# Three instead of two of the eight experts taken in two token groups, at other places in the order

**Profile.** The page is one execution under the profiler, slowest core; times in us unless marked ns, Lnnn a source line. Parts: engine busy times, 40 slices in busy tenths (PEclk is TensorE's granted clock), DMA queues, the critical chain, the costliest instruction groups (busy, mean ns, idle before and its releaser), DMA issues.

```text
span 1358.5 us, 26119 instructions
## 1 busy us (share of the span) xinstructions
PE 1316.6 (97%) x11966; PEld 732.7 (54%) x11966; DVE 318.3 (23%) x543; ACT 296.4 (22%) x562; POOL 74.2 (5%) x124
## 2 busy tenths in 40 slices
PE   7999999999999998999999999999999889999998
PEld 4886788887787543445355333444354333353545
DVE  2565544443465311001011001001010010010012
ACT  3545444442544210111001110110101001101010
POOL 2041000000112110000000000000000000000000
PEclk9999999999999998999999999999999999999999
DMA  9324465518135497998999999999999999999993
GB/s 364 130 80 185 151 249 189 186 62 309 48 117 198 178 417 305 418 368 351 414 384 419 411 422 407 422 419 421 410 418 422 412 420 422 409 420 423 418 424 150
DMA packets 76132, 433.74 MB, mean 319 GB/s; under 512 B 5940, under 2 KB 10740, under 8 KB 66932
## 3 DMA queue, kind: packets, MB, share of 16 engines
q1 hardware_dynamic: 73476, 423.11, 77.0%
q0 software_dynamic: 2544, 8.93, 1.8%
HBM read 427.15 MB, written 4.86 MB: 318 GB/s over the span
## 4 chain that ended last, share of the span: by engine, by line
PE 84%; DMA 6%; DVE 3%; SPq 2%; ACT 2%; POOL 1%; issue 1%; DVEq 0%; ACTq 0%
PE ps L1214 28%; PE ps L1243 16%; PE ps L1208 6%; PE ps L798 4%; PE ps L922 4%; DMA wmem<-in_w_exp_gate_dram 3%; PE ps L1050 3%; PE ps L1052 3%; PE ps L1051 3%; DMA wmem<-in_w_exp_down_dram 2%; PE ps L1238 2%; PE ps L1227 2%; SPq L707 2%; PE ps L1076 1%; PE ps L1074 1%; PE ps L1075 1%
## 5 line engine op out<-in xcount | busy, mean ns | idle before, releaser
L1214 PE MATMUL ps<-wmem,stage 128*32 128x448 f32 x1728 | 220.2, 544 | 0.8 <-DVE stage L2378 0.6
L1216 PE MATMUL ps<-wmem,stage 128*32 128x448 f32 x576 | 220.1, 544 | 0.0
L1214 PE MATMUL ps<-wmem,vbuf 128*32 128x448 f32 x1728 | 217.6, 539 | 0.0
L1216 PE MATMUL ps<-wmem,vbuf 128*32 128x448 f32 x576 | 217.5, 539 | 0.0
L1243 PE MATMUL ps<-wmem,qkT 128*32 128x256 f32 x2052 | 150.8, 379 | 0.0
L1245 PE MATMUL ps<-wmem,qkT 128*32 128x256 f32 x684 | 150.6, 379 | 0.0
L1214 PEld LDWEIGHTS ps<-wmem,stage 128*32 128x32 f32 x1728 | 73.0, 111 | 142.1 <-issue 138.9
L2396 DVE TENSOR_TENSOR hT<-ps,hT 96x448 f32<-96x448 f32 (+1 forms) x44 | 24.8, 613 | 521.7 <-PE ps L1216 417.2
L1214 PEld LDWEIGHTS ps<-wmem,vbuf 128*32 128x32 f32 x1728 | 70.9, 110 | 140.9 <-issue 140.2
L1243 PEld LDWEIGHTS ps<-wmem,qkT 128*32 128x32 f32 x2052 | 83.2, 110 | 62.9 <-issue 6.0
L2187 DVE TENSOR_TENSOR unit_rounded<-wmem,unit_rounded 128x1024 fp32r<-128x1024 f32 (+1 forms) x72 | 76.9, 1131 | 29.4 <-ACT unit_rounded L1567 28.9
(11 more groups left out here) (295 smaller groups left out, 1894.8 us busy)
## 6 DMA issues: line engine op xcount, KB each, us to landing
wmem<-in_w_exp_gate_dram SPq DMA_DIRECT2D x64, 1792.0 KB, 31.0
wmem<-in_w_exp_up_dram SPq DMA_DIRECT2D x64, 1792.0 KB, 29.9
wmem<-in_w_exp_down_dram SPq DMA_DIRECT2D x32, 2048.0 KB, 29.9
wmem<-in_w_exp_down_dram SPq DMA_DIRECT2D x32, 1536.0 KB, 29.3
wmem<-in_w_in_dram SPq DMA_DIRECT2D x4, 3072.0 KB, 17.2
wmem<-in_w_ff_up_dram SPq DMA_DIRECT2D x5, 2048.0 KB, 9.8
wmem<-in_w_ff_gate_dram SPq DMA_DIRECT2D x5, 2048.0 KB, 8.5
wmem<-in_w_ff_down_dram SPq DMA_DIRECT2D x5, 2048.0 KB, 8.6
```

The lines of the kernel that those rows point to most:

```text
L1214: pe.matmul(o[g * GROUP:(g + 1) * GROUP, :], xe[q % 2][:, k, g * GROUP:(g + 1) * GROUP], w[:, at:at + CH], start=(k == 0), stop=(k == KD - ...
L1216: mm = pe.matmul(o[MANY:P, :], xe[q % 2][:, k, i * GROUP:(i + 1) * GROUP], w[:, beside:beside + CH], start=(k == 0), stop=(k == KD - 1), s ...
```

**Timings so far.**

- median of three runs: 1359.78 us
- the profiled execution's own time: 1360.27 us
- its span: 1358.5 us
- TensorE busy (matmul): 1316.6 us, 97%
- VectorE, ScalarE, GpSimd busy: 318.3, 296.4, 74.2 us
- read from HBM: 427.15 MB
- chain that ended last: PE 84%, DMA 6%, DVE 3%, SPq 2%, ACT 2%

**Reference program.**

```python
def moe_swiglu(h, w_router, w_gate, w_up, w_down):       # 256 tokens, width 1024, hidden 3584, float32
    t = h.reshape(-1, D)
    logits = (t @ w_router).astype(jnp.float32)
    top_val, top_idx = lax.top_k(logits, TOP_K)           # TOP_K = 2 of N_EXPERTS = 8
    top_w = jax.nn.softmax(top_val, axis=-1)
    gates = jnp.sum(jax.nn.one_hot(top_idx, N_EXPERTS) * top_w[..., None], axis=1)
    y = jnp.zeros_like(t)
    for e in range(N_EXPERTS):
        y = y + gates[:, e:e + 1] * ((silu(t @ w_gate[e]) * (t @ w_up[e])) @ w_down[e])
    return y
```

**Patch.** Three experts, those with the fewest tokens, are taken in two groups; they stand second, fourth and seventh. The router finds a third smallest count, the test for the other path uses that third count, the three are sorted by number, and the tables are closed up three times instead of twice.

```diff
-SMALL = [2, 5]
+SMALL = [1, 3, 6]
 BIG = [q for q in range(E) if q not in SMALL]
...
-R_MASK, R_COUNT, R_DIFF, R_ALL = (9, 19), 28, 30, 43
+R_MASK, R_COUNT, R_DIFF, R_ALL = (9, 19), 30, 32, 49
...
-                for i, less in ((0, less_one), (1, less_two)):
+                for i, less in ((0, less_one), (1, less_two), (2, less_three)):
                     n = E - 1 - i
                     here, after = last[:, :, 0:n], last[:, :, 1:n + 1]
                     done(pool.tensor_tensor(less, after, here, ALU.subtract))
...
                 for j, q in enumerate(BIG):
-                    ins = pool.tensor_copy(placed[:, :, q:q + 1], less_two[:, :, j:j + 1])
+                    ins = pool.tensor_copy(placed[:, :, q:q + 1], less_three[:, :, j:j + 1])
                 done(ins)
...
-                dve.tensor_tensor(ends[:, 0:1], few_rev[:, 0:1], few_rev[:, 1:2], ALU.min).then_inc(r_dve, 1)
-                routed[0] += 1
-                done(dve.tensor_tensor(ends[:, 1:2], few_rev[:, 0:1], few_rev[:, 1:2], ALU.max))
...
+                done(dve.tensor_tensor(pair[:, 0:1], few_rev[:, 0:1], few_rev[:, 1:2], ALU.min))
+                done(dve.tensor_tensor(pair[:, 1:2], few_rev[:, 0:1], few_rev[:, 1:2], ALU.max))
+                done(dve.tensor_tensor(ends[:, 0:1], pair[:, 0:1], few_rev[:, 2:3], ALU.min))
+                done(dve.tensor_tensor(ends[:, 2:3], pair[:, 1:2], few_rev[:, 2:3], ALU.max))
+                done(dve.tensor_tensor(pair[:, 2:3], pair[:, 1:2], few_rev[:, 2:3], ALU.min))
+                done(dve.tensor_tensor(ends[:, 1:2], pair[:, 0:1], pair[:, 2:3], ALU.max))
...
-                done(dve.tensor_scalar(spare[:, 0:1], fewest[:, 1:2], -1.0, KEY0 + P - 4 * FEW + 0.5, ALU.mult, ALU.add))
+                done(dve.scalar_tensor_tensor(out=key[:, 2, :], in0=key[:, 1, :], scalar=fewest[:, 1:2], in1=key[:, 1, :],
+                                              op0=ALU.is_lt, op1=ALU.mult))
+                done(dve.tensor_reduce(fewest[:, 2:3], key[:, 2, 1:E], AX.X, ALU.max))
+                done(dve.tensor_scalar(spare[:, 0:1], fewest[:, 2:3], -1.0, KEY0 + P - 4 * FEW + 0.5, ALU.mult, ALU.add))
```

More of the change, by code:

```diff
@@ L302, in trunk @@
         most = sb("most", [P, 1])
-        key = sb("key", [P, 2, E])
+        key = sb("key", [P, 3, E])
         cmax = sb("cmax", [P, 1], I32)
@@ L375, in trunk @@
         slots_at, first_at, second_at, gates_at = [placed[:, 2 * i:2 * i + 2, :] for i in range(4)]
-        less_one, less_two, weighed = table(72, 9, E - 1), table(135, 9, E - 2), table(72, 9, E)
-        is_few, behind, rev_few = table(189, 2, E), table(205, 2, E), table(221, 2, E)
-        few_rev, fewest, ends, spare = (table(237 + 2 * i, 2) for i in range(4))
+        less_one, less_two, less_three = table(72, 9, E - 1), table(135, 9, E - 2), table(72, 9, E - 3)
+        weighed, rev_few = table(72, 9, E), table(72, 3, E)
+        is_few, behind = table(189, 3, E), table(213, 3, E)
+        few_rev, fewest, ends, spare, pair = (table(237 + 3 * i, 3) for i in range(5))
         hh_r = vbuf_r[:].rearrange("p a b c -> p a (b c)")
@@ L2282, in share_gates @@
                 rev = con[:, C_REV:C_REV + E]
-                done(dve.tensor_tensor(is_few, key[:], fewest.unsqueeze(2).broadcast_to([P, 2, E]), ALU.is_equal))
-                done(dve.tensor_tensor(rev_few, is_few, rev.unsqueeze(1).broadcast_to([P, 2, E]), ALU.mult))
+                done(dve.tensor_tensor(is_few, key[:], fewest.unsqueeze(2).broadcast_to([P, 3, E]), ALU.is_equal))
+                done(dve.tensor_tensor(rev_few, is_few, rev.unsqueeze(1).broadcast_to([P, 3, E]), ALU.mult))
                 done(dve.tensor_reduce(few_rev, rev_few, AX.X, ALU.max))
-                dve.tensor_tensor(ends[:, 0:1], few_rev[:, 0:1], few_rev[:, 1:2], ALU.min).then_inc(r_dve, 1)
-                routed[0] += 1
-                done(dve.tensor_tensor(ends[:, 1:2], few_rev[:, 0:1], few_rev[:, 1:2], ALU.max))
-                done(dve.tensor_tensor(behind, rev.unsqueeze(1).broadcast_to([P, 2, E]), ends.unsqueeze(2).broadcast_to([P, 2, E]),
+                done(dve.tensor_tensor(pair[:, 0:1], few_rev[:, 0:1], few_rev[:, 1:2], ALU.min))
[4 more added lines that the diff above has]
+                done(dve.tensor_tensor(ends[:, 1:2], pair[:, 0:1], pair[:, 2:3], ALU.max))
+                done(dve.tensor_tensor(behind, rev.unsqueeze(1).broadcast_to([P, 3, E]), ends.unsqueeze(2).broadcast_to([P, 3, E]),
                                        ALU.is_le))
```

**Effect.** The kernel now needs 0.72% less time.

| | before | after |
|---|---|---|
| median | 1360.1 us | 1349.82 us |
| lowest to highest | 1358.98 to 1360.73 (4 runs) | 1349.58 to 1351.55 (4 runs) |
| profiled execution, its span | 1360.27, 1358.5 us | 1349.81, 1347.9 us |
| TensorE busy | 1316.6 us | 1290.4 us |
| last weight load landed | 1340.5 us | 1331.6 us |

The kernel is faster by 10.3 us, a ratio of 0.9928 with a 95% interval of 0.9911 to 0.9945. 1343 was predicted, with a range of 1334 to 1353. The span fell by 10.6 us: the last load lands 8.9 us earlier, and what follows it is 1.7 us shorter.

The account below looks back on a forecast made before the run. The weight stream was taken to bound the kernel where the change acts. A stream 9 us earlier and a later last hold-up together save 17 us, less under 1 us of router steps: 1359.8 to 1343 us, range 1334 to 1353.

Parts of the forecast that it names:

- The weight stream bounds this part of the kernel: From 750 to 1300 us the DMA engines never pause, at 418 GB/s, with TensorE nearly level with them.
- most turns into waits for loads: Where the change acts, about 30 us leave TensorE but the bytes stay, so most of it becomes waits for loads.
- The stream gets 9 us earlier: From 600 to 750 us, slots come free sooner: 25 GB/s more, 3.8 MB, all later loads 9 us earlier.
- The last hold-up by a load falls at the first load of half 15: At the end, the last hold-up moves from 1171.47 to 1268, less 9 is 1259; half 15 before began near 1276.
- the first term: The stream from 600 to 750 us no longer held by a full ring: all later loads 9 us earlier.
- the step: At the end, the last hold-up falls at half 15's first load, near 1259 us; 17 us saved with the earlier stream.
- that term: At the end, the last hold-up at half 15's first load, 22 loads after 1171.47; worth 8 us beside the 9.
- another miss: A milder miss, from 600 to 750 us: the early 9 us do not come back, giving 1352 us.
- The added router steps: In the router, added tiny vector operations cost under 1 us.
- The path over all tokens: Taken if the third smallest expert has over 64 tokens: 56 serial steps, near 3,600 us; 0.07 chance of slower overall.

**Why the prediction was right in direction and too large in size.**

The main cause of the measured 10.3 us is that the weight stream, the 192 loads of expert weights that pass through a ring of 10 slots, no longer pauses between 600 and 750 us. A small expert in second place (64 token slots in two groups, less work for TensorE) lets TensorE release ring slots sooner there, so that the stream runs at 416 instead of 393 GB/s and every later load comes earlier; the last one lands at 1331.6 instead of 1340.5 us. The end moves with the loads because TensorE is held up by them, for the last time at 1171.4 us before and at 1300.7 us after. With the first small expert put back to third place, and still three of them, the kernel took 1358.06 us; with the first one second and no third small expert, 1352.22 or 1353.34 us by the place of the other.

Point by point:

- *The weight stream bounds this part of the kernel.* Right. With 9% fewer weight bytes the kernel before took 1345.19 us, and the changed kernel 1308.52.
- *Of the third small expert's saved TensorE work, about 30 us, most turns into waits for loads.* Right in kind, the size a little low: with the lighter loads the change is worth 36.7 us, and with the real ones 10.3. TensorE's recorded waits for loads rose from 11.9 to 26.6 us, and a half of the fourth expert took 54.9 us where the same work took 41.2 in the second. Beside an early stream, the third small expert itself gives about 2.4 us (1352.22 against 1349.82).
- *The stream gets 9 us earlier.* Right: the last load lands 8.9 us earlier, and moving the first small expert back to third place, with three of them still, cost 8.2 us.
- *The last hold-up by a load falls at the first load of half 15, near 1259 us, after which TensorE runs at its own pace; worth 8 us beside the first term.* (The eight experts are worked in 16 halves, 0 to 15, of 12 loads each.) This is the step that failed. Its first part held: that load landed at 1259.4 us. But TensorE came to it only at 1261.2 us, after a wait for a down load that ended at 1251.4, and in half 15 it was held up three more times, for 2.8 us, the last time until 1300.7 us by the first down load of half 14, whose turn comes late in half 15. The kernel ended 47.2 us after that landing. So half 15 began 14.2 us earlier than before, 1261.2 against 1275.4, and gave 3.6 us of that back: 10.6 us of the span, where 17 were forecast. The missing 6.4 us are these 3.6, the 2.2 from 1259 to 1261.2, and 0.6 since half 15 of before was put at 1276. With the last small expert sixth instead of seventh, the kernel took 1351.74 us, 1.9 us more, not 8; there TensorE waited for no load after 1089.7 us, and its own work set the end.
- *Why that term was mis-sized.* The prediction spaced the loads by the mean rate, 1.835 MB at 418 GB/s or 4.39 us, up to the first load of half 15. That held: the 22 loads landed within 96.8 us before, and 97 were forecast. Behind that load it followed none. From it to the last of all, 15 loads on, they landed 72.2 us apart after and 72.3 before, 4.8 us each; in the 112 loads ahead, from 64 to 176, they landed 4.50 us apart in both. The first down load of half 14, eight loads on and 14.9 MB, came 41.3 us behind the first of half 15, where 418 GB/s give 35.7. At its pace of before, 36.1 us from the start of half 15 to that load's first matmul, TensorE would have come to it at 1297.3 us: after a landing at 1295.1, as the mean rate gives it, but ahead of the real one at 1300.7. So the mean rate would have let the step stand, and the real spacing did not.
- *The range.* The measured time lies within 1334 to 1353, but the range reached that far for another miss, 1352 if the early 9 us did not come back, and they did. That the time still fell inside is luck.
- *Where the rate went.* The 418 GB/s counts all traffic, not the weights alone. From 1240 us to the end the queue that GpSimd drives (picked rows and the last kept rows) moved 2.49 MB, which at 418 GB/s is 6.0 us of the stream. Of these 2.38 MB, or 5.7 us, fell into the 41.3 us between those two landings, which were 5.6 us longer than the mean rate gives; over the 22 loads that came as forecast the same queue moved 0.01 MB. The Trainium skill, page "DMA: Bandwidth & Descriptors", section "Issuing engines are not separate DMA queues", says that transfers issued by different engines interleave on the same 16 DMA engines. The trace fits that: the DMA share stays near 1.01 until 1310 us while the weight loads come at wider spacing. No run took these transfers away, so this part is argued and not shown.
- *The added router steps cost under 1 us.* The first expert matmul starts at 482.0 us in both traces. *The path over all tokens* was not taken: the trace after has the matmuls of the two groups.

**What to carry to other kernels.**

When a stream of loads is the limit, ask of every change in compute where it lets the stream start or resume earlier: work saved where the buffer is full moves all later loads, and work saved later mostly lengthens waits (here 8.2 us against 2.4). Predict the end load by load: set each landing against the time at which the compute comes to that load, up to the last of all; the last load that is waited for, plus the compute behind it, is the end. Take the spacing of loads from their own landings in that stretch rather than from a mean rate that counts other traffic. To see what saved work would be worth without the stream, lighten the loads and leave the compute alone.

**What the runs showed of the hardware.**

The parts of one load drift apart. Each load signals 16 parts, and the trace has the time of each: in the changed kernel, for load 32 the first ended at 607.4 us and the last at 609.2; after 700 us of stream without a pause the last load's first part ended at 1319.1 us and its last at 1331.6, and a load counts as landed only with its last part. This shows in the stretches at the end of the changed kernel, where the weight loads run out:

```profile
1320.00:1330.00 10.00, 10.00 (x192) 5.99 (x186) 0.54 (x2) 0.00 (x0) 0.00 (x0) 1.00 0.48 202
1330.00:1340.00 10.00, 10.00 (x178) 5.81 (x171) 1.11 (x2) 1.14 (x3) 0.00 (x0) 1.00 0.02 6
```

The rate halves at 1320 us, 10 us before the last weights are there. The Trainium skill, page "DMA: Bandwidth & Descriptors", section "Why a DMA increments its semaphore by 16 and not by 1", says that the engines of one DMA finish independently and that only the full count means that all data landed; the trace agrees, with 12.5 us between first and last.

A pause of the stream cost the parts that were ahead. With two small experts, second and seventh, the stream ran at 400 GB/s from 1050 to 1100 us, after four large experts in a row, where the changed kernel's ran at 413. By the end the first parts had lost about 9 us (1328.3 us for the last load against 1319.1 in the changed kernel), and the last landing moved from 1331.6 to 1333.2 us only.

The granted clock fell in places where TensorE had just been held up. It was 0.83 from 1250 to 1260 us after, a stretch with 3.4 us at the lower level, 1.2 GHz, following a wait of 2.1 us for a down load; it was also 0.83 from 635 to 645 us before, where the only wait ahead was one of 1.1 us for VectorE. In the first of these stretches sixteen matmuls took 5.35 us, and 3.65 us at 1197.88 in the same trace:

```profile
1197.88 3.65 PE ps L1239 x16
...
1251.41 5.35 PE ps L1239 x16
```

That these 1.7 us cost nothing is argued and not shown: TensorE was held up by loads three times after them, the last time until 1300.7 us.
